# Eight-core decoder layer: attention sums and denominators laid out in PSUM by residues of 4

## The chip, the cores and the metric

The kernel runs on the eight cores of one Trainium2 chip. Each core computes half of one of four prompt sequences (1024 tokens) and 16 tokens of the sampling batch. The cores don't talk to each other. The metric is the device time of the slowest core in microseconds; lower is better.

## The reference, cut to what matters

One layer of a hybrid decoder: a gated feed-forward block, a mixing layer, and a second feed-forward block. The part that is touched here is group A of the mixing layer, an attention of 8 heads with 128 channels, in which every query attends in three dilations at once: the last 128 positions, the last 512 in steps of 4, the last 2048 in steps of 16. The three results are merged by their softmax denominators.

```python
DILATED = ((128, 1), (512, 4), (2048, 16))
q, k, v = qa, ka, va                       # (B, S, 8 heads, 128), q and k normed
for win, dil in DILATED:                   # keys of the query's own residue mod dil
    logits = q . k * HEAD_DIM ** -0.5 + rel_bias[bucket(distance)]   # -inf outside of the window
    m, p = max(logits), exp(logits - m);  s = sum(p);  o = p @ v
out = sum_d exp(m_d - mx) * o_d / sum_d exp(m_d - mx) * s_d          # over the three dilations
```

## The kernel before

**Layout.** Activations are kept transposed, 128 channels on the partitions and tokens along the free dimension. Weights are the stationary operand of most matmuls. The layer runs as `ffn_*("P0")` and `ffn_*("P1")` (the previous and the own half of the sequence), the mixing layer, the output projection, and `ffn_*("P2")`; the matmuls at L618 and L644 are the feed-forward's, those at L1411 and L1390 and L1370 the mixing layer's projections, those at L1861 the output projection's. Each engine has its own program; they meet at counting semaphores only.

**The order of the work.** `mix_plan` writes out by hand one order that all engines follow. First the `v` projections. Then 40 slots of a projection item `z` (sixteen 512-column matmuls at L1411 on TensorE; an eviction at L1597 on VectorE; a square at L535 on ScalarE; its sum at L521 on TensorE; Ln and Exp at L967 and L969; one or two multiplications at L1605 to L1615 on VectorE). From slot 16 on, each slot is followed by three or two attention steps `("a", t)`, so t = 0 to 59 lie in these slots. Then 24 slots of narrower projections (`w` at L1370, `u` at L1390), the spatial gating (`mix`, L1400, evicted at L1581) and the statistics of the output norm (squares of finished heads by ScalarE at L535, their sums by TensorE at L521, `cn` and `cg` on VectorE at L1628 and L1636), with 21 more attention steps strewn in, and the last three steps by themselves.

**An attention step.** The 80 steps are 8 heads of 10 items. An item is 512 columns of scores, a bank of PSUM. Items 0, 1, 6, 7 have dilation 1, items 2, 3, 8, 9 dilation 4 (two residues each), items 4 and 5 dilation 16 (eight residues each). In step t the engines do:

- TensorE (`attn_pe`): scores of item t into a bank (L1711), then the sums of item t-3.
- VectorE (`attn_dve`): scores times the scale plus the bias table of the head, PSUM to SBUF `tmp` (L1781 for dilation 1, L1784 for the others).
- ScalarE (`attn_act`): Exp into the bf16 tile `Pt` (L1805).

There is no maximum: the three dilations add up directly. Each head has two halves of 512 queries; half 0 is summed in bank 4 (O, weighted values) and bank 6 (Dn, denominators), half 1 in banks 5 and 7. These four banks are zeroed by VectorE (L1795, L1796) and then only added to. Column c of these banks is query c of the half. So the sums of an item go:

- dilation 1: L1727 three matmuls (128, 128, 256 columns) of V blocks into contiguous columns of O; L1737 two of 256 columns with ones as weights into contiguous columns of Dn.
- dilation 4: L1727 four matmuls of 128 columns into every fourth column of O; L1737 two of 256 columns, each two residues, into every fourth column of Dn, residue after residue.
- dilation 16, for both halves: L1750 eight matmuls of 32 columns into every sixteenth column of O; L1752 one of 256 columns, eight residues of 32, into Dn.

**The end of a half** (`half_act`, `half_dve`; one step behind the half's last item, that is at t = 9 and 13 of each ten): Ln of Dn into SBUF `rden` (L1816), Exp with scale -1 (L1818), and O times `rden` into the bf16 tile CAT, in token order (L1792). CAT is then read by squares and the output projection. In `out_pe` TensorE waits for the last of the 16 halves, and fills the time with one third of the output projection that doesn't need it.

Banks: in the z slots scores, projections and statistics share banks 0 to 3 in turn, so each waits until the holder four back has been read; from the first `w` on the banks in turn are 0 to 2.

Of the kernel before, what the change touches and what calls it, by code (L numbers as in the profile page):

```python
# [8 lines left out]
AF = mybir.ActivationFunctionType  # L9
ALU = mybir.AluOpType  # L10
# [11 lines left out]
SCALE = 128 ** -0.5  # L22
# [68 lines left out]
def item_parts(t):  # L91


    if t in (0, 1):
        q0, k0 = (0, 7) if t == 0 else (256, 9)
    elif t in (6, 7):
        q0, k0 = (512, 11) if t == 6 else (768, 13)
    if t in (0, 1, 6, 7):
        return [(0, 128, k0 * 128, 1, q0, 1), (128, 128, (k0 + 2) * 128, 1, q0 + 128, 1), (256, 256, (k0 + 1) * 128, 1, q0, 1)]
    if t in (2, 3, 8, 9):  # L100
        out = []
        for i in range(2):
            r = (t % 2) * 2 + i
            half = 0 if t < 4 else 1
            for j, ct in enumerate((1, 2) if half == 0 else (3, 2)):
                out.append((i * 256 + j * 128, 128, ct * 512 + r, 4, half * 512 + r, 4))
        return out
    return [(i * 64, 64, (t - 4) * 8 + i, 16, (t - 4) * 8 + i, 16) for i in range(8)]


class Kernel:
# [1582 lines left out]
    def attn_pe(self, e, t):  # L1694
        if t == 0:
            self.banks.use = [0, 1, 2, 3]
            self.act_before = self.banks.count["act"]
            self.pt_free = {}
            self.n_pt = 0
            e.wait_ge(self.kt_in, 16)  # L1700
        if t < 83:
            if t < 80:
                h = t // 10
                if t % 10 == 0:
                    self.head_wait(e, h)
                    e.wait_ge(self.zn_set, 8 + 4 * (h + 1))
                    if h == 6:
                        e.wait_ge(self.kt2_in, 16)
                ps = self.group(e, ("s", t), "dve")
                for c, n, k0, ks, q0, qs in item_parts(t % 10):  # L1710
                    m = e.matmul(ps[:, c:c + n], lhsT=self.KT[:, h, k0:k0 + 127 * ks + 1:ks], rhs=self.CAT[:, h, q0:q0 + (n - 1) * qs + 1:qs],  # L1711
                                 start=True, stop=True)
                self.complete(m, ("s", t))
            if t >= 3:
                b = t - 3
                h, it = b // 10, b % 10
                i, half = h % 2, 0 if it < 4 else 1
                pt = self.Pt[b % 4]
                if it == 0 or it == 4:
                    e.wait_ge(self.od_zero, 2 * h + half + 1)  # L1720
                e.wait_ge(self.pt_set, b + 1)
                if it not in (4, 5):
                    O, Dn = self.PS[4 + half], self.PS[6 + half]
                    for c, n, k0, ks, q0, qs in item_parts(it):
                        v = self.V1[i][:, k0 // 128 - 7, :] if ks == 1 else self.V4[i][:, k0 // 512 - 1, k0 % 4, :]
                        o = q0 - half * 512
                        m = e.matmul(O[:, o:o + (n - 1) * qs + 1:qs], lhsT=v, rhs=pt[:, c:c + n], start=False, stop=False, skip_group_check=True)  # L1727
                    m.then_inc(self.pt_used, 1)
                    self.n_pt += 1
                    q0 = item_parts(it)[0][4] - half * 512  # L1730
                    for j in range(2):
                        if it in (0, 1, 6, 7):
                            out, src = Dn[:, q0:q0 + 256], pt[:, j * 256:(j + 1) * 256]
                        else:
                            out = Dn.rearrange("p (c r) -> p r c", r=4)[:, q0:q0 + 2, :]
                            src = pt.rearrange("p (r x c) -> p r x c", r=2, x=2)[:, :, j, :]
                        m = e.matmul(out, lhsT=self.ones[1], rhs=src, start=False, stop=False, skip_group_check=True)  # L1737
                    if it == 9:
                        self.complete(m, ("od", h, 1))
                        self.pt_free[b] = (self.psum_full, self.banks.n)  # L1740
                    else:
                        m.then_inc(self.pt_used, 1)
                        self.n_pt += 1
                        self.pt_free[b] = (self.pt_used, self.n_pt)
                else:
                    r0 = (it - 4) * 8
                    for hf in range(2):
                        O, Dn = self.PS[4 + hf], self.PS[6 + hf]
                        for r in range(8):
                            e.matmul(O[:, r0 + r:512:16], lhsT=self.V16[i][:, r0 + r, :], rhs=pt[:, r * 64 + hf * 32:r * 64 + hf * 32 + 32],  # L1750
                                     start=False, stop=False, skip_group_check=True)
                        m = e.matmul(Dn.rearrange("p (c r) -> p r c", r=16)[:, r0:r0 + 8, :], lhsT=self.ones[1],  # L1752
                                     rhs=pt.rearrange("p (r c) -> p r c", r=8)[:, :, hf * 32:hf * 32 + 32], start=False, stop=False, skip_group_check=True)
                        if hf == 0 and it == 5:
                            self.complete(m, ("od", h, 0))
                    m.then_inc(self.pt_used, 1)
                    self.n_pt += 1
                    self.pt_free[b] = (self.pt_used, self.n_pt)

    def attn_dve(self, e, t):  # L1760
        if t == 0:
            e.wait_ge(self.act_freed, self.act_before)
            for half in range(2):
                e.memset(self.PS[4 + half][:, :], 0.0)
                e.memset(self.PS[6 + half][:, :], 0.0).then_inc(self.od_zero, 1)
            for j in range(2):
                e.wait_ge(self.vf_out[j], 64)
                e.wait_ge(self.vbf_out[j], 128)
        if t < 84:
            if t < 80:  # L1770
                h, it = t // 10, t % 10
                pb = self.PB[h % 2]
                if it == 0:
                    self.head_wait(e, h)
                e.wait_ge(self.psum_full, self.banks.full["s", t])
                if t >= 2:
                    e.wait_ge(self.pt_set, t - 1)
                ps, tm = self.bank_of(("s", t)), self.tmp[t % 2]
                if it in (0, 1, 6, 7):
                    c = B_1A if it == 0 else B_1B  # L1780
                    e.scalar_tensor_tensor(out=tm, in0=ps, scalar=SCALE, in1=pb[:, c:c + 512], op0=ALU.mult, op1=ALU.add).then_inc(self.dve_freed, 1)  # L1781
                else:
                    r, c, n = (8, B_16, 64) if it in (4, 5) else (2, B_4A if it < 4 else B_4B, 256)
                    e.scalar_tensor_tensor(out=tm.rearrange("p (r c) -> p r c", r=r), in0=ps.rearrange("p (r c) -> p r c", r=r), scalar=SCALE,  # L1784
                                           in1=pb[:, c:c + n].unsqueeze(1).to_broadcast([128, r, n]), op0=ALU.mult, op1=ALU.add).then_inc(self.dve_freed, 1)
            for half, lag in ((0, 9), (1, 13)):
                if t >= lag and (t - lag) % 10 == 0 and (t - lag) // 10 < 8:
                    self.half_dve(e, (t - lag) // 10, half)

    def half_dve(self, e, h, half):  # L1790
        e.wait_ge(self.den_set, 2 * h + half + 1)
        e.tensor_tensor(out=self.CAT[:, h, half * 512:half * 512 + 512], in0=self.PS[4 + half][:, :], in1=self.rden[half], op=ALU.mult).then_inc(self.half_set, 1)  # L1792
        if h < 7:
            e.wait_ge(self.half_set, 2 * h + half + 1)
            e.memset(self.PS[4 + half][:, :], 0.0)  # L1795
            e.memset(self.PS[6 + half][:, :], 0.0).then_inc(self.od_zero, 1)  # L1796
# [13 lines left out]
    def half_act(self, e, h, half):  # L1810
# [2 lines left out]
        else:  # L1813
            e.wait_ge(self.half_set, 2 * h + half - 1)
        e.wait_ge(self.psum_full, self.banks.full["od", h, half])
        e.activation(out=self.rden[half], in_=self.PS[6 + half][:, :], func=AF.Ln).then_inc(self.den_ln, 1)  # L1816
        e.wait_ge(self.den_ln, 2 * h + half + 1)
        e.activation(out=self.rden[half], in_=self.rden[half], func=AF.Exp, scale=-1.0).then_inc(self.den_set, 1)  # L1818

# [133 lines left out]
    return np.where(dist < max_exact, dist, large).astype(np.int32)  # L1953


def make_in_maps(inputs):
    f = lambda k: np.asarray(inputs[k], np.float32)
    cont = np.ascontiguousarray
# [62 lines left out]
    i = key[:, None]  # L2021
    for h in range(8):
# [8 lines left out]
        for half in range(2):  # L2031
# [3 lines left out]
                m16[:64] = NEG  # L2035
            a, c = J[1]
            a4, c4 = J[4]
            pb[half, h] = np.concatenate([c if half else no, a, a, c, c, a, a, c, c4 if half else no, a4, c4, m16], axis=1)

    cwk, cwv, cmk, cmv = f("cache_win_k")[0], f("cache_win_v")[0], f("cache_mem_k")[0], f("cache_mem_v")[0]  # L2040
    maps = []
# [56 lines left out]
```

## Time and profile before

| what | us |
|---|---|
| timed runs | 3589.20 and 3851.83 |
| their median | 3720.51 |
| profiled execution, its own time | 3588.2 |
| its span, slowest core (core 4) | 3586.7 |
| spans of the eight cores | 3572.8 to 3586.7 |
| granted TensorE clock, mean of a core | 0.993 to 0.996 |

The two timed runs lie far apart, and the median of two is the middle between them; the profiled execution agrees with the lower one. The rows below are of core 4, in microseconds from the start of its span. PE is TensorE's matmuls, PEld its weight loads, DVE VectorE, ACT ScalarE, POOL GpSimd. A matmul's length holds its way through the array, so that neighbours overlap; what one costs is the distance from its start to the next start.

### The profile page before, as it was taken

What the parts mean: (1) busy time and instruction counts of PE and PEld (TensorE: products, weight loads), DVE (VectorE), ACT (ScalarE), POOL (GpSimd) and SP (SyncE); (2) the same over time, 40 slices, a digit from 0 to 9 for tenths busy, and PEclk for the clock granted to TensorE, in tenths of its full rate; (3) what the DMA queues carried; (4) which work ended last, traced back from release to release, by engine and by line L of the source; (5) the groups of instructions that cost most, each with busy time, mean ns of one, the idle gap of its engine ahead of it and who ended that gap; (6) DMA issues with size and microseconds to landing.
All of it is one profiled execution on the core that took longest, in us unless ns stands there. A gap on an engine that the chain in (4) does not pass through costs nothing.

```text
span 3586.7 us, 58410 instructions; the slowest of 8 cores (3572.8 to 3586.7 us)
## 1 busy us (share of the span) xinstructions
PE 3506.3 (98%) x22564; PEld 2147.1 (60%) x22708; DVE 1384.5 (39%) x2536; ACT 681.8 (19%) x1278; POOL 291.0 (8%) x559
## 2 busy tenths in 40 slices
PE   7999999999999999999999999998999999999999
PEld 3666666666667444444444465665666666666666
DVE  3434333333332334333323322666644343333333
ACT  3111000000365000101000155553430000000000
POOL 0101000000000111021111000000000001000000
PEclk9999999999999999999999999999999999999999
DMA  6745535353644666468675567453454435353435
GB/s 149 124 80 94 106 57 94 60 89 55 128 124 97 115 119 108 83 117 136 113 128 89 97 174 175 113 134 82 102 110 74 82 60 94 62 87 68 80 60 131
DMA packets 139835, 363.25 MB, mean 101 GB/s; under 512 B 38032, under 2 KB 66064, under 8 KB 116528
## 3 DMA queue, kind: packets, MB, share of 16 engines
q0 software_dynamic: 78912, 278.96, 45.5%
q1 hardware_dynamic: 60656, 80.55, 7.1%
q8 instruction: 190, 3.11, 0.4%
q14 instruction: 77, 0.63, 0.1%
HBM read 604.93 MB, written 33.46 MB: 178 GB/s over the span
## 4 chain that ended last, share of the span: by engine, by line
PE 93%; DMA 3%; DVE 1%; issue 1%; ACT 1%; SPq 0%; DVEq 0%; ACTq 0%; POOL 0%; POOLq 0%
PE ps L618 51%; PE ps L644 25%; PE ps L1861 3%; PE ps L1411 3%; PE ps L1370 2%; PE ps L937 2%; PE ps L906 2%; PE ps L521 1%; DMA arena<-xpT 1%; PE ps L1711 1%; DMA arena<-w1d 1%; PE ps L1390 1%; DMA arena<-ctile 1%; DMA arena<-w1gu 0%; PE ps L1727 0%
## 5 line engine op out<-in xcount | busy, mean ns | idle before, releaser
L618 PE MATMUL ps<-arena 128*128 128x347 bf16 (+2 forms) x11200 | 1863.7, 329 | 10.7 <-DMA arena<-w1gu 5.1
L618 PEld LDWEIGHTS ps<-arena 128*128 128x128 bf16 x11264 | 1102.1, 98 | 758.9 <-issue 11.3
L644 PE MATMUL ps<-arena 128*128 128x347 bf16 (+2 forms) x5596 | 948.8, 329 | 8.2 <-DMA arena<-w1d 4.6
L644 PEld LDWEIGHTS ps<-arena 128*128 128x128 bf16 x5632 | 550.2, 98 | 381.8 <-issue 11.6
L718 DVE SCALAR_TENSOR_TENSOR arena<-ps,arena 128x347 f32<-128x347 f32 (+2 forms) x768 | 431.6, 562 | 535.7 <-PE ps L644 534.3
L668 ACT ACTIVATE arena<-arena 128x347 f32<-128x347 f32 (+2 forms) x352 | 185.4, 527 | 2267.3 <-DVE arena L703 2267.2
L703 DVE TENSOR_TENSOR arena<-ps,arena 128x347 f32<-128x347 f32 (+2 forms) x352 | 197.9, 562 | 720.3 <-PE ps L618 714.7
L708 DVE TENSOR_TENSOR arena<-arena,ps 128x347 bf16<-128x347 f32 (+2 forms) x352 | 197.1, 560 | 292.2 <-PE ps L618 287.9
L705 DVE TENSOR_TENSOR arena<-arena 128x347 f32<-128x347 f32 (+2 forms) x352 | 198.4, 564 | 271.9 <-ACT arena L668 271.9
L535 ACT ACTIVATE arena<-arena 128x347 bf16<-128x347 f32 (+5 forms) x339 | 171.8, 522 | 189.7 <-DVE arena L1597 73.0
L1411 PE MATMUL ps<-arena 128*128 128x512 bf16 x618 | 142.2, 379 | 1.2
L521 PE MATMUL ps<-arena 128*128 128x346 bf16 (+3 forms) x322 | 103.3, 339 | 39.4 <-ACT arena L535 36.6
L744 POOL DMA_DIRECT2D arena<-w1d x192 | 101.5, 534 | 415.2 <-PE ps L644 396.9
L732 POOL DMA_DIRECT2D arena<-w1gu x88 | 47.2, 537 | 961.7 <-PE ps L618 788.3
L573 ACT ACTIVATE arena<-arena 128x512 bf16<-128x512 f32 (+2 forms) x160 | 101.8, 636 | 116.3 <-DVE arena L1921 69.4
L1861 PE MATMUL ps<-arena 128*128 128x347 bf16 (+1 forms) x768 | 120.8, 312 | 0.0
L1411 PEld LDWEIGHTS ps<-arena 128*128 128x128 bf16 x640 | 62.5, 98 | 72.2 <-issue 1.6
L1861 PEld LDWEIGHTS ps<-arena 128*128 128x128 bf16 x768 | 75.5, 98 | 38.8 <-issue 0.4
L1370 PE MATMUL ps<-arena 128*128 128x256 bf16 x768 | 88.4, 276 | 2.1 <-ACT arena L573 1.7
L1370 PEld LDWEIGHTS ps<-arena 128*128 128x128 bf16 x768 | 75.8, 99 | 13.6 <-issue 3.2
L521 PEld LDWEIGHTS ps<-arena 128*128 128x128 bf16 x339 | 33.5, 99 | 74.1 <-issue 56.7
L732 POOL DMA_DIRECT2D arena<-w2gu x44 | 23.2, 528 | 656.8 <-PE ps L618 598.8
(179 smaller groups left out, 1392.0 us busy)
## 6 DMA issues: line engine op xcount, KB each, us to landing
arena<-w1gu POOLq DMA_DIRECT2D x88, 1024.0 KB, 8.7
arena<-w2gu POOLq DMA_DIRECT2D x44, 1024.0 KB, 7.9
arena<-win POOLq DMA_DIRECT2D x36, 1024.0 KB, 9.2
arena<-w1d POOLq DMA_DIRECT2D x128, 256.0 KB, 5.3
arena<-ctile POOLq DMA_DIRECT2D x80, 256.0 KB, 6.0
arena<-w2d POOLq DMA_DIRECT2D x64, 256.0 KB, 5.0
arena<-w1d POOLq DMA_DIRECT2D x64, 192.0 KB, 4.6
hscr<-arena SPq DMA_DIRECT2D x16, 520.0 KB, 5.3
```

The lines of the kernel that those rows point to most:

```text
L521: m = e.matmul(ps[:, :n], lhsT=self.ones[ones_n], rhs=self.sq[s % 3][:, :n], start=first, stop=last)
L535: e.activation(out=self.sq[s % 3][:, :n], in_=src, func=AF.Square).then_inc(self.sq_full, 1)
L618: m = e.matmul(ps[:, :n], lhsT=self.WP[q % 4][:, k * NCH + ko, :], rhs=XN[:, ko, t0:t0 + n], start=(ko == 0), stop=(ko == NCH - 1))
L644: m = e.matmul(ps[:, :n], lhsT=WD[d % 4][:, k, :], rhs=ACTB[:, k, t0:t0 + n], start=(k == 0), stop=(k == gn - 1))
L668: e.activation(out=sg[:, :n], in_=sg[:, :n], func=AF.Silu).then_inc(self.silu_set, 1)
L703: e.tensor_tensor(out=sg[:, :n], in0=self.bank_of(gate)[:, :n], in1=rst[:, t0:t0 + n], op=ALU.mult).then_inc(self.dve_freed, 1)
L705: e.tensor_tensor(out=sg[:, :n], in0=sg[:, :n], in1=rst[:, t0:t0 + n], op=ALU.mult).then_inc(self.sgm_set, 1)
L708: e.tensor_tensor(out=self.ACTB[p][:, f - g0, t0:t0 + n], in0=sg[:, :n], in1=self.bank_of(up)[:, :n], op=ALU.mult).then_inc(self.dve_freed, 1)
L718: e.scalar_tensor_tensor(out=self.R[:, m, t0:t0 + n], in0=self.bank_of(d)[:, :n], scalar=0.5, in1=self.R[:, m, t0:t0 + n], op0=ALU.mult, o ...
L1370: m = e.matmul(ps[:, 0:256], lhsT=XN[:, ko, b * 128:(b + 1) * 128], rhs=self.WR[q % 4][:, ko, :], start=(ko == 0), stop=(ko == NCH - 1))
L1411: m = e.matmul(ps, lhsT=self.WR[q % 4][:, ko, (h % 2) * 128:(h % 2) * 128 + 128], rhs=XN[:, ko, t0:t0 + n], start=(ko == 0), stop=(ko == N ...
L1861: mm = e.matmul(ps[:, :n], lhsT=self.WR[q % 4][:, ko, (m % 2) * 128:(m % 2) * 128 + 128], rhs=self.CAT[:, ko, t0:t0 + n], start=(ko == chu ...
```

## The change

The four banks of sums get another order. Column 128 r + c now holds the query 4 c + r of the half, so that each residue of 4 is a contiguous block.

- Dilation 4 writes contiguous blocks of 128 (O) and 256 (Dn) columns.
- Dilation 1 writes a quarter of its columns into each block. For that its P must be in residue order too: within each 256 columns VectorE reads the scores with step 4 and writes `tmp` without, as two instructions of 256 columns instead of one of 512. Its bias tables come from the host in that order. Matmuls read P and write O and Dn in four runs of 32 or 64 columns.
- Dilation 16 writes 32 columns with step 4 instead of 16.
- Ln and the multiplication at a half's end read O and Dn across the blocks (a jump of 128 columns between neighbours, then back), and write in token order as before.

```diff
+def sums_of(ps, dil, i, n):
+
+
+    if dil == 1:
+        return ps.rearrange("p (r c) -> p r c", r=4)[:, :, 32 * i:32 * (i + n)]
+    return ps[:, 128 * i:128 * (i + n)]
...
                     for c, n, k0, ks, q0, qs in item_parts(it):
                         v = self.V1[i][:, k0 // 128 - 7, :] if ks == 1 else self.V4[i][:, k0 // 512 - 1, k0 % 4, :]
-                        o = q0 - half * 512
-                        m = e.matmul(O[:, o:o + (n - 1) * qs + 1:qs], lhsT=v, rhs=pt[:, c:c + n], start=False, stop=False, skip_group_check=True)
+                        if dil == 1:
+                            q = (q0 - half * 512) // 128
+                            src = pt[:, c // 256 * 256:c // 256 * 256 + 256].rearrange("p (r c) -> p r c", r=4)
+                            src = src[:, :, c % 256 // 4:(c % 256 + n) // 4]
+                        else:
+                            q, src = q0 % 4, pt[:, c:c + n]
+                        m = e.matmul(sums_of(O, dil, q, n // 128), lhsT=v, rhs=src, start=False, stop=False, skip_group_check=True)
...
-                            out, src = Dn[:, q0:q0 + 256], pt[:, j * 256:(j + 1) * 256]
+                            out = sums_of(Dn, 1, (q0 - half * 512) // 128, 2)
+                            src = pt[:, j * 256:(j + 1) * 256].rearrange("p (r c) -> p r c", r=4)
                         else:
-                            out = Dn.rearrange("p (c r) -> p r c", r=4)[:, q0:q0 + 2, :]
+                            out = sums_of(Dn, 4, q0 % 4, 2).rearrange("p (r c) -> p r c", r=2)
...
-                            e.matmul(O[:, r0 + r:512:16], lhsT=self.V16[i][:, r0 + r, :], rhs=pt[:, r * 64 + hf * 32:r * 64 + hf * 32 + 32],
+                            e.matmul(O.rearrange("p (s c b) -> p b s c", s=4, b=4)[:, (r0 + r) // 4, (r0 + r) % 4, :], lhsT=self.V16[i][:, r0 + r, :], rhs=pt[:, r * 64 + hf * 32:r * 64 + hf * 32 + 32],
                                      start=False, stop=False, skip_group_check=True)
-                        m = e.matmul(Dn.rearrange("p (c r) -> p r c", r=16)[:, r0:r0 + 8, :], lhsT=self.ones[1],
+                        m = e.matmul(Dn.rearrange("p (s c b) -> p b s c", s=4, b=4)[:, r0 // 4:r0 // 4 + 2], lhsT=self.ones[1],
...
-                    e.scalar_tensor_tensor(out=tm, in0=ps, scalar=SCALE, in1=pb[:, c:c + 512], op0=ALU.mult, op1=ALU.add).then_inc(self.dve_freed, 1)
+                    for j in range(0, 512, 256):
+                        x = e.scalar_tensor_tensor(out=tm[:, j:j + 256].rearrange("p (r c) -> p r c", r=4),
+                                                   in0=ps[:, j:j + 256].rearrange("p (c r) -> p r c", r=4), scalar=SCALE,
+                                                   in1=pb[:, c + j:c + j + 256].rearrange("p (r c) -> p r c", r=4), op0=ALU.mult, op1=ALU.add)
+                    x.then_inc(self.dve_freed, 1)
...
-        e.tensor_tensor(out=self.CAT[:, h, half * 512:half * 512 + 512], in0=self.PS[4 + half][:, :], in1=self.rden[half], op=ALU.mult).then_inc(self.half_set, 1)
+        e.tensor_tensor(out=self.CAT[:, h, half * 512:half * 512 + 512].rearrange("p (c r) -> p c r", r=4),
+                        in0=self.PS[4 + half].rearrange("p (r c) -> p c r", r=4), in1=self.rden[half].rearrange("p (c r) -> p c r", r=4),
+                        op=ALU.mult).then_inc(self.half_set, 1)
...
-        e.activation(out=self.rden[half], in_=self.PS[6 + half][:, :], func=AF.Ln).then_inc(self.den_ln, 1)
+        e.activation(out=self.rden[half].rearrange("p (c r) -> p c r", r=4), in_=self.PS[6 + half].rearrange("p (r c) -> p c r", r=4),
+                     func=AF.Ln).then_inc(self.den_ln, 1)
```

## Rows read from the trace of the kernel before

**Rows 1.** The page: busy time by engine; the chain that ended last.
```profile
PE 3506.3 (98%) x22564; PEld 2147.1 (60%) x22708; DVE 1384.5 (39%) x2536; ACT 681.8 (19%) x1278; POOL 291.0 (8%) x559
...
PE 93%; DMA 3%; DVE 1%; issue 1%; ACT 1%; SPq 0%; DVEq 0%; ACTq 0%; POOL 0%; POOLq 0%
```

**Rows 2.** Busy us by stretch: length, engines (instructions), PEclk, DMA share, GB/s.
```profile
2250.00:2404.00 154.00, 150.91 (x1085) 97.59 (x1102) 91.76 (x150) 87.34 (x148) 3.17 (x6) 1.00 0.49 123
2404.00:2503.00 99.00, 85.62 (x636) 60.93 (x638) 64.56 (x126) 40.77 (x90) 2.11 (x4) 0.96 0.39 89
2503.00:2530.00 27.00, 18.86 (x116) 12.39 (x116) 12.77 (x25) 15.21 (x32) 0.00 (x0) 0.69 0.00 1
```

**Rows 3.** TensorE's waits, 2250 to 2404: us in total, times, longest.
```profile
PE ps L1711 <- DVE arena L1597: 1.3, 5, 0.4
PE ps L521 <- DVE arena L1781: 0.8, 1, 0.8
```

**Rows 4.** TensorE's waits, 2404 to 2530, first and last of eight.
```profile
PE ps L521 <- ACT arena L535: 15.2, 8, 5.7
...
PE ps L1390 <- DVE arena L1784: 0.3, 1, 0.3
```

**Rows 5.** Timeline of TensorE, 2330 to 2345: start, length, line, shapes, count.
```profile
2335.13 0.40 PE L1727 MATMUL ps<-arena 128*128 128x128 bf16 x3
2335.37 0.38 PE L1737 MATMUL ps<-arena 128*128 128x256 bf16 x2
2335.59 1.15 PE L1711 MATMUL ps<-arena 128*128 128x64 bf16 x8
...
2342.77 0.60 PE L1727 MATMUL ps<-arena 128*128 128x128 bf16 x4
2343.17 0.64 PE L1737 MATMUL ps<-arena 128*128 128x256 bf16 x2
2343.60 0.43 PE L1711 MATMUL ps<-arena 128*128 128x128 bf16 x3
2343.86 0.40 PE L1750 MATMUL ps<-arena 128*128 128x32 bf16 x8
2344.09 0.38 PE L1752 MATMUL ps<-arena 128*128 128x256 bf16 x1
2344.27 0.44 PE L1750 MATMUL ps<-arena 128*128 128x32 bf16 x8
2344.54 0.38 PE L1752 MATMUL ps<-arena 128*128 128x256 bf16 x1
```

**Rows 6.** Timeline of TensorE, 2495 to 2530 (in brackets idle time, and who ended it).
```profile
2505.03 0.83 PE L521 MATMUL ps<-arena 128*128 128x347 bf16 x2 [5.67 <-ACT arena L535]
...
2522.47 1.14 PE L1737 MATMUL ps<-arena 128*128 128x256 bf16 x2
2523.33 1.14 PE L1727 MATMUL ps<-arena 128*128 128x128 bf16 x4
```

**Rows 7.** VectorE by line and shape, 1600 to 2530: busy us, mean ns, idle before.
```profile
L1781 DVE SCALAR_TENSOR_TENSOR arena<-ps,arena 128x512 f32<-128x512 f32 x32 | 21.4, 683 | 7.2 <-ACT arena L1805 4.2 <-PE ps L1711 2.9
...
L1792 DVE TENSOR_TENSOR arena<-ps,arena 128x512 bf16<-128x512 f32 x16 | 11.1, 691 | 35.9 <-ACT arena L1818 35.9
...
L1557 DVE TENSOR_REDUCE arena<-arena 128x2 f32<-128x256 f32 x16 | 6.7, 420 | 1.6
...
L1223 DVE TENSOR_REDUCE arena<-ps 128x256 f32<-128x512 f32 x2 | 1.4, 682 | 0.0
L1234 DVE TENSOR_REDUCE arena<-ps 128x32 f32<-128x96 f32 x4 | 1.0, 250 | 1.8 <-PE ps L1145 1.8
```

**Rows 8.** Timeline of VectorE, 2500 to 2530.
```profile
2503.05 1.27 DVE L1784 SCALAR_TENSOR_TENSOR arena<-ps,arena 128x512 f32<-128x512 f32 x2
```

**Rows 9.** Timeline of ScalarE, 2499 to 2530.
```profile
2499.78 0.58 ACT L1816 ACTIVATE arena<-ps 128x512 f32<-128x512 f32 x1
...
2525.42 0.60 ACT L1816 ACTIVATE arena<-ps 128x512 f32<-128x512 f32 x1 [2.28 <-PE ps L1737]
```

More of the change, by code:

```diff
@@ L1723, in attn_pe @@
                     O, Dn = self.PS[4 + half], self.PS[6 + half]
+                    dil = 1 if it in (0, 1, 6, 7) else 4
                     for c, n, k0, ks, q0, qs in item_parts(it):
                         v = self.V1[i][:, k0 // 128 - 7, :] if ks == 1 else self.V4[i][:, k0 // 512 - 1, k0 % 4, :]
-                        o = q0 - half * 512
-                        m = e.matmul(O[:, o:o + (n - 1) * qs + 1:qs], lhsT=v, rhs=pt[:, c:c + n], start=False, stop=False, skip_group_check=True)
+                        if dil == 1:
[5 more added lines that the diff above has]
+                        m = e.matmul(sums_of(O, dil, q, n // 128), lhsT=v, rhs=src, start=False, stop=False, skip_group_check=True)
                     m.then_inc(self.pt_used, 1)
                     self.n_pt += 1
-                    q0 = item_parts(it)[0][4] - half * 512
+                    q0 = item_parts(it)[0][4]
                     for j in range(2):
-                        if it in (0, 1, 6, 7):
-                            out, src = Dn[:, q0:q0 + 256], pt[:, j * 256:(j + 1) * 256]
+                        if dil == 1:
+                            out = sums_of(Dn, 1, (q0 - half * 512) // 128, 2)
+                            src = pt[:, j * 256:(j + 1) * 256].rearrange("p (r c) -> p r c", r=4)
                         else:
-                            out = Dn.rearrange("p (c r) -> p r c", r=4)[:, q0:q0 + 2, :]
+                            out = sums_of(Dn, 4, q0 % 4, 2).rearrange("p (r c) -> p r c", r=2)
                             src = pt.rearrange("p (r x c) -> p r x c", r=2, x=2)[:, :, j, :]
@@ L1749, in attn_pe @@
                         for r in range(8):
-                            e.matmul(O[:, r0 + r:512:16], lhsT=self.V16[i][:, r0 + r, :], rhs=pt[:, r * 64 + hf * 32:r * 64 + hf * 32 + 32],
+                            e.matmul(O.rearrange("p (s c b) -> p b s c", s=4, b=4)[:, (r0 + r) // 4, (r0 + r) % 4, :], lhsT=self.V16[i][:, r0 + r, :], rhs=pt[:, r * 64 + hf * 32:r * 64 + hf * 32 + 32],
                                      start=False, stop=False, skip_group_check=True)
-                        m = e.matmul(Dn.rearrange("p (c r) -> p r c", r=16)[:, r0:r0 + 8, :], lhsT=self.ones[1],
-                                     rhs=pt.rearrange("p (r c) -> p r c", r=8)[:, :, hf * 32:hf * 32 + 32], start=False, stop=False, skip_group_check=True)
+                        m = e.matmul(Dn.rearrange("p (s c b) -> p b s c", s=4, b=4)[:, r0 // 4:r0 // 4 + 2], lhsT=self.ones[1],
+                                     rhs=pt.rearrange("p (b s c) -> p b s c", b=2, s=4)[:, :, :, hf * 32:hf * 32 + 32], start=False, stop=False, skip_group_check=True)
                         if hf == 0 and it == 5:
@@ L1953, in _rel_bucket, with order @@
     return np.where(dist < max_exact, dist, large).astype(np.int32)
+def order(n, m):
+    return np.arange(n).reshape(n // m, m).T.reshape(-1)
 def make_in_maps(inputs):
@@ L2037, in make_in_maps @@
             a4, c4 = J[4]
-            pb[half, h] = np.concatenate([c if half else no, a, a, c, c, a, a, c, c4 if half else no, a4, c4, m16], axis=1)
+            pairs = [np.concatenate(x, axis=1)[:, order(256, 4)] for x in ((c if half else no, a), (a, c), (c, a), (a, c))]
+            pb[half, h] = np.concatenate(pairs + [c4 if half else no, a4, c4, m16], axis=1)
     cwk, cwv, cmk, cmv = f("cache_win_k")[0], f("cache_win_v")[0], f("cache_mem_k")[0], f("cache_mem_v")[0]
```

## The prediction, before the changed kernel was run

> **What bounds the kernel now.** I read the page first. TensorE is busy for 3506.3 of 3586.7 us and 93% of the chain that ended last is TensorE's own [rows 1]; the reader is to see that nothing counts here but what TensorE does, or what it waits for. Then I cut out the attention, the only part that the change touches, from 2250 us (just behind its first step) to 2530 us, and asked for the busy time by stretch. The three stretches differ [rows 2]. In the first (154 us, a projection's sixteen 512-column matmuls between every two or three attention steps) TensorE is busy for 150.9 us, VectorE for only 91.8 and ScalarE for 87.3. In the second (99 us, narrower matmuls in between) TensorE is busy for 85.6. In the last (27 us, almost nothing in between) for 18.9, at a granted clock of 0.69, so for much of it at 1.2 GHz instead of 2.4. The waits say the same: in the first stretch 2.1 us of waiting on other engines in all [rows 3], in the other two 20.8 us over the eight rows, 15.2 of them for the squares that ScalarE makes (the first and the last stand there) [rows 4]. So a microsecond of TensorE saved in the first stretch comes off the time, and one saved later only where no chain of DVE and ACT ends behind it.
>
> Then the attention's matmuls one after the other. Names are the code's: an item is one step's 512 columns; items 0, 1, 6, 7 have dilation 1, items 2, 3, 8, 9 dilation 4, items 4, 5 dilation 16. The rows give starts and lengths, and a matmul's length holds the pipe's filling; the cost is the distance from one start to the next.
>
> **What the write step costs.** Dilation 4 now: four 128-column matmuls of L1727 start at 2342.77, two 256-column ones of L1737 at 2343.17, and the scores of the step behind it at 2343.60 [rows 5]. From 2342.77 to 2343.60 is 0.83 us, and the first score matmul behind it is late by another 0.04 (of 0.26 us for the three scores, 0.22 are their 512 columns at the rate below). That is 0.87 us for 1024 columns, 0.85 ns a column. Dilation 1, same columns, contiguous outputs: 2335.13 to 2335.37 for L1727 and to 2335.59 for L1737 [rows 5]; the latter is 0.22 us for 512 columns, 0.43 ns a column, and both are 0.44 us. In both cases L1727 reads P as one contiguous run and its weights as contiguous V, and differs only in the output: step 4 against step 1. So a step-4 write into PSUM halves the rate, and the item loses 0.43 us. Half of it is in the O matmuls, half in the Dn matmuls.
>
> **The change, part by part.**
> (1) Dilation 4: O goes to one block of 128 and Dn to one of 256 contiguous columns. 4 items in each of 8 heads are 32, each 0.43 us cheaper. By the plan, with scores of step t ahead of the sums of step t-3, 22 of them lie in the first stretch and 10 behind it; of these seven run at the full clock and three at the half, where the two L1737 take 0.86 us (2522.47 to 2523.33) instead of the 0.43 from 2343.17 to 2343.60, so twice 0.43 us are in it [rows 5, 6]. Gross: 22 x 0.43 = 9.5; 7 x 0.43 = 3.0; 3 x 0.86 = 2.6; 15.1 us in all, which is the most the change can give.
> (2) Dilation 16: step 16 becomes step 4. The eight 32-column matmuls of L1750 take from 2343.86 to 2344.09, 29 ns each; the 256-column one of L1752 0.18 us, and the L1750 group behind it 0.27 instead of 0.23, together 0.22 us or 0.85 ns a column, the price of step 4 [rows 5]. Both steps cost double, so nothing changes: 0. The ends are 0 (step 4 priced as the row of dilation 4) and, were step 4 in runs of 32 back at full rate, -0.11 us on each of the 32 L1752, -3.5; I take 0, by the dilation-4 row.
> (3) Dilation 1: reads and writes become four runs of 32 or 64 columns with a jump between. No row has runs of 32 written contiguously. The near end is the contiguous rate, 0. The far end is L1752, which reads P in eight runs of 32 and costs double, although its output step alone accounts for that: +0.43 us an item. I take 0, because inside a run every write is beside the last, which is what the two items above differ in. The far end is the rival below.
> (4) L1781: one 512-column instruction becomes two of 256, reading PSUM with step 4. A 512-column one takes 683 ns [rows 7], two back to back 1.27 us [rows 8], so 0.09 overlaps; 256 columns less are 0.26 us less (682 of L1223 against 420 of L1557), so 0.42 each [rows 7]. Two are 0.84 - 0.09 = 0.75, +0.07 us an item, 32 items, 2.2 us of VectorE. In the first stretch VectorE is idle for 62 of 154 us [rows 2], so it is hidden; if that cover went, the 23 items of dilation 1 there would cost 1.6. What the step itself costs: the nearest row is L1234, which reads 96 PSUM values with an inner step of 32, in 250 ns; contiguous ones would be 420 - 160 x 1.02 = 257 [rows 7]. So the step is free: I take 0. The upper end is a second cycle per element, +0.53 us an item.
> (5) L1792 reads PSUM with an outer walk over columns and an inner jump of 128 (16 instructions, 691 ns now [rows 7]), L1816 the same on ScalarE (16, 0.58 us) [rows 9]. VectorE: 0 by the same row. No ScalarE row reads with a step; the ends are 0 and all of its length again, +0.58 us. I take 0, since VectorE's row is the nearest. Of the 16, those at 2499.78 and 2525.42 have TensorE waiting soon behind them [rows 9]: 2 x 0.58 at worst.
> (6) The bias tables only have another order in memory: same bytes, 0. No semaphore, DMA or queue is touched.
>
> The Trainium skill, page "Vector Engine (DVE) Microarchitecture Reference", section 5.2 (SBUF access granule), says that a stream which hops every element costs 1.7 to 2.5 ns a column instead of 1.05. By it, if it held for PSUM, (4) would be +0.35 to +0.75 us an item; the L1234 row speaks against that here.
>
> **What is kept.** First stretch: 9.5, less some 0.7 for bank waits that grow (the five on L1597 and the one on L1781 of [rows 3], when TensorE comes 0.4 to 0.9 us earlier to the fourth next bank). Second: of 3.0 I keep 1.5, since the squares and banks that TensorE waits for are at the end of chains of which part starts with TensorE and part not. Third: the first of the three items runs into the 5.67 us wait that ends at 2505.03 [rows 6] and gives nothing; the other two, the ones whose L1727 and L1737 run up to 2523.33 and right behind it, stand ahead of the last Ln, nothing waits between them, and give 1.7. The split of L1781 costs 0.3 behind the first stretch. Sum: 9.5 - 0.7 + 1.5 + 1.7 - 0.3 = 11.7 us. The profiled execution's own time is 3588.2 us (span 3586.7): 3588.2 - 11.7 = **3576.5 us**. The two timed runs are 3589.2 and 3851.83, and their median, 3720.51, is only the middle between them; the sum stands against the former, which the profiled one agrees with.
>
> **Rivals.**
> *Short runs cost what a step costs (the other side).* Place: L1727 and L1737 of dilation 1. Price: 0.43 us on 32 items, 23 of them in the first stretch: +9.9 against -9.5 there, about even later (9 against 10), +1.0 for waits and the split of L1781: 3588.2 + 1 = 3589 us, slower by a hair; with later items fully paid 3592. It decides from 0.39 us an item on. For it: L1752's 8 runs of 32 run at half rate. Against: so do L1727's single runs of 128, with the same factor. The Trainium skill's page "PSUM — Partial Sum Buffer", Specifications (TRN2), has PSUM lines of 8 bytes and says that "any non-contiguous AP slows matmuls significantly"; taken at its word it is this rival, while lines of two values would charge only at the ends of a run.
> *The saving turns into waits.* If the first stretch is paced by the loop of projection, VectorE, ScalarE and statistics, and not by TensorE, bank waits eat half of the 9.5: 3588.2 - 4.7 - 1.5 = 3582 us. For it: the six waits of [rows 3] are on VectorE. Against: they are 2.1 us in 154.
> *Reading PSUM with a step is slow on DVE and ACT.* +0.53 on L1781 and L1792, +0.58 on L1816. VectorE in the first stretch 92 + 23 x 0.6 + 10 x 0.5 = 111 of 154 us, still hidden apart from some 1.5 us of bank waits; behind it 9 items, 6 halves, perhaps 5 us exposed: 3576.5 + 6.5 = 3583 us.
> *The edit does not do what it says*: contiguous blocks but another limit, such as the weight load. Against: the dilation-1 items load weights of the same shape and run at 0.43 ns a column. It would be 3588; under 2 in 100, and held in the first rival.
>
> **How the numbers follow.** Forecast 0.75, short runs 0.08, waits 0.09, slow reads 0.08. The likeliest's own range is 3568 to 3584: it is bounded by 15.1 plus (2)'s 3.5 below and half of the gain above, and the two undisturbed times of this program (3588.2, 3589.2) differ by 1 us. The 80% range is 3565 to 3592. Faster or slower by over 2% (72 us; about what a measurement of this kernel can tell from no change) is out of reach of every case above, since all L1727 and L1737 matmuls together cost 32 x 0.87 + 32 x 0.44 = 42 us: 0.01 each, within 2% 0.98.
>
> **What would show it.** Right: in dilation-4 items the distance L1727 to the next L1711 falls from 0.83 to 0.44 us, and that of dilation-1 items stays at 0.46; L1752's stays at 0.18; the new L1781 halves take 0.42 us each; L1792 and L1816 stay at 0.69 and 0.58; waits in the first stretch stay under 4 us; everything behind the attention comes about 12 us earlier. Wrong: dilation-1 items at 0.85 us, halves above 0.5 us, or a first stretch as long as before with more idle TensorE.

## The result, and the profile after

The changed kernel takes 3584.88 us (median of all 27 runs) against 3589.19 (of 26); the ratio is 0.9983, with an interval of 0.9975 to 0.9991, so 6 us less with 3 to 9 left open. Runs in which one half of the chip had a lower clock are in these two medians but in no ratio, and the medians without them are 3582.2 and 3588.4. A second set (e9) gave 0.9980 (0.9969 to 0.9992). The forecast was 11.7 us less. The slowest core's span fell from 3586.7 to 3577.2, but cores differ: the first attention score starts between 2233 and 2249 us, by core, before and after, so most of that spread lies ahead of the attention. All rows from here on are therefore of core 4, as those of before, and I compare stretches of it that begin and end with the same matmul.

The change's own terms first. TensorE's timeline of the changed kernel (start, length, line, shapes, count); L1741 is what was L1727, L1752 what was L1737, L1765 and L1767 the dilation-16 pair:

```profile
2312.33 0.38 PE L1741 MATMUL ps<-arena 128*128 128x128 bf16 x4
2312.55 0.38 PE L1752 MATMUL ps<-arena 128*128 128x256 bf16 x2
2312.77 0.38 PE L1719 MATMUL ps<-arena 128*128 128x128 bf16 x3
2312.99 0.40 PE L1765 MATMUL ps<-arena 128*128 128x32 bf16 x8
2313.22 0.38 PE L1767 MATMUL ps<-arena 128*128 128x256 bf16 x1
2313.39 0.44 PE L1765 MATMUL ps<-arena 128*128 128x32 bf16 x8
...
2319.43 0.40 PE L1741 MATMUL ps<-arena 128*128 128x128 bf16 x3
2319.67 0.38 PE L1752 MATMUL ps<-arena 128*128 128x256 bf16 x2
2319.89 3.62 PE L1419 MATMUL ps<-arena 128*128 128x512 bf16 x15
```

A dilation-4 item, 2312.33 to 2312.77, is 0.44 us (0.83 and 0.04 behind it in [rows 5]), so 0.43 less. A dilation-1 item, now written in four runs, is still 0.46 (2319.43 to 2319.89). Dilation 16 is as before, 0.23 and 0.17. VectorE and ScalarE by line and shape (busy us, mean ns | idle before), same kernel, first in the stretch with the wide projections, then for ScalarE up to 2530:

```profile
L1797 DVE SCALAR_TENSOR_TENSOR arena<-ps,arena 128x256 f32<-128x256 f32 x48 | 17.5, 415 | 4.9 <-ACT arena L1826 4.9
...
L1811 DVE TENSOR_TENSOR arena<-ps,arena 128x512 bf16<-128x512 f32 x10 | 6.9, 692 | 23.9 <-ACT arena L1840 23.9
```

```profile
L1837 ACT ACTIVATE arena<-ps 128x512 f32<-128x512 f32 x16 | 9.3, 579 | 0.6 <-PE ps L1752 0.6
```

Halves of 415 ns (0.42 expected), the multiplication at 692 (691 in [rows 7]), Ln at 579 ns (0.58 in [rows 9]): reading PSUM with a step of 4 (VectorE) or with jumps of 128 columns (both engines) costs nothing that these rows show. So each part costs what was forecast, and the question is where the rest went. TensorE from its first attention score to the first narrow projection, which is the first stretch of the prediction, before and after (timelines, start first; of each kernel the beginning, then the end):

```profile
2248.22 1.07 PE L1711 MATMUL ps<-arena 128*128 128x128 bf16 x10
...
2404.88 1.36 PE L1370 MATMUL ps<-arena 128*128 128x256 bf16 x11 [0.40 <-DVE arena L1784]
```

```profile
2246.55 1.07 PE L1719 MATMUL ps<-arena 128*128 128x128 bf16 x10
...
2398.54 0.71 PE L1378 MATMUL ps<-arena 128*128 128x256 bf16 x5 [0.40 <-DVE arena L1803]
```

156.7 us became 152.0 (to within 0.05 us on all eight cores of both): 4.7 less, where 22 items gave 9.5 and I had kept 8.8. By the same reading the rest of the attention, up to the output projection's first matmul (2525.03 before, 2515.71 after), went from 120.2 to 117.2, 3.0 less, where I had kept 1.5 + 1.7 - 0.3 = 2.9. In all 7.7 us on this core. This second part varies more, from 119.1 to 120.2 us over the cores before and from 116.5 to 117.2 after (to 118.9 in e9, the changed kernel again). The end of the attention in TensorE's timeline, before (beside [rows 6]) and after:

```profile
2521.08 0.83 PE L521 MATMUL ps<-arena 128*128 128x346 bf16 x2 [3.06 <-ACT arena L535]
...
2525.03 4.38 PE L1861 MATMUL ps<-arena 128*128 128x347 bf16 x24
```

```profile
2513.38 0.83 PE L529 MATMUL ps<-arena 128*128 128x346 bf16 x2 [3.62 <-ACT arena L543]
2514.00 0.63 PE L1741 MATMUL ps<-arena 128*128 128x128 bf16 x4
...
2515.71 4.07 PE L1883 MATMUL ps<-arena 128*128 128x347 bf16 x24
```

The last two items, at the half clock, take 1.71 us (2514.00 to 2515.71), 0.86 each; in [rows 6] the two Dn matmuls of one of them alone took that. TensorE's waits in the first stretch of the changed kernel (us, times, longest) name who took the difference:

```profile
PE ps L1719 <- DVE arena L1605: 3.4, 5, 0.8
PE ps L1419 <- ACT arena L975: 1.4, 5, 0.3
PE ps L529 <- DVE arena L1797: 0.8, 1, 0.8
PE ps L1719 <- DVE arena L1797: 0.2, 1, 0.2
```

In [rows 3] the first was 1.3, and the second wasn't there. Both come once a head. (The view counts from the end of the matmul before, which it models; from start to start, as below, each of these stalls is some 0.2 us longer.) The timeline of all engines of the changed kernel at one such place:

```profile
2349.02 0.69 DVE L1811 TENSOR_TENSOR arena<-ps,arena 128x512 bf16<-128x512 f32 x1 [2.08 <-ACT arena L1840]
2349.37 0.38 PE L529 MATMUL ps<-arena 128*128 128x512 bf16 x1
...
2349.96 0.48 DVE L1816 MEMSET ps<- 128x512 f32 x1 [0.25 <-PE ps L529]
...
2350.50 0.48 DVE L1817 MEMSET ps<- 128x512 f32 x1
2350.69 0.38 PE L1752 MATMUL ps<-arena 128*128 128x256 bf16 x2
2350.89 0.67 DVE L1605 TENSOR_TENSOR arena<-ps,arena 128x512 f32<-128x512 f32 x1
...
2351.71 0.63 PE L1719 MATMUL ps<-arena 128*128 128x128 bf16 x4 [0.64 <-DVE arena L1605]
2351.71 0.63 ACT L543 ACTIVATE arena<-arena 128x512 bf16<-128x512 f32 x1 [2.80 <-DVE arena L1605]
...
2352.25 0.67 ACT L975 ACTIVATE arena<-ps,arena 128x512 f32<-128x512 f32 x1
...
2353.07 1.24 PE L1419 MATMUL ps<-arena 128*128 128x512 bf16 x5 [0.28 <-ACT arena L975]
```

The projection is done when L529 starts, at 2349.37. VectorE ends the half (L1811), zeroes its two banks (L1816, L1817), and only then evicts the projection (L1605, from 2350.89). The third scores of the slot want that bank, and TensorE, which is ready for them at 2350.69 + 0.22 = 2350.91, starts them at 2351.71: 0.80 us. ScalarE's square of the same projection waits for L1605 too; the Ln of the statistics (L975) stands behind the square and frees the bank that the next projection takes: 2352.41 + 0.22 = 2352.63 against 2353.07, 0.44 us. (Each pair of numbers is the start of the Dn pair plus its 512 columns; the one at 2352.41 stands in the same timeline.) The same place in the kernel before, TensorE alone:

```profile
2355.62 0.64 PE L1737 MATMUL ps<-arena 128*128 128x256 bf16 x2
2356.48 0.63 PE L1711 MATMUL ps<-arena 128*128 128x128 bf16 x4 [0.22 <-DVE arena L1597]
...
2357.34 0.64 PE L1737 MATMUL ps<-arena 128*128 128x256 bf16 x2
2357.84 1.46 PE L1411 MATMUL ps<-arena 128*128 128x512 bf16 x6
```

There the two stalls were 2356.48 - 2355.62 - 0.43 = 0.43 us and 2357.84 - 2357.34 - 0.43 = 0.07. Both grew by 0.37, and what grew them are items 8 and 9, one ahead of each: of the 0.43 us that each saved, 0.37 were spent within a microsecond.

### The profile page after: what moved, and what is told of

It reads as the page before. It is cut to its first block, busy times and chain, and to the rows that moved or that the text cites. A ratio compares the mean times of both kernels' runs of the same rounds, so it can differ in the third digit from the quotient of the medians.

```text
span 3577.2 us, 58586 instructions; the slowest of 8 cores (3564.9 to 3577.2 us)
## 1 busy us (share of the span) xinstructions
PE 3499.1 (98%) x22708; PEld 2137.0 (60%) x22708; DVE 1385.8 (39%) x2568; ACT 682.0 (19%) x1278; POOL 291.0 (8%) x559
## 4 chain that ended last, share of the span: by engine, by line
PE 93%; DMA 2%; DVE 2%; issue 1%; ACT 1%; SPq 0%; DVEq 0%; ACTq 0%; POOL 0%; POOLq 0%
PE ps L626 51%; PE ps L652 25%; PE ps L1883 3%; PE ps L1419 3%; PE ps L1378 2%; PE ps L945 2%; PE ps L914 2%; PE ps L529 1%; DMA arena<-w1d 1%; DMA arena<-xpT 1%; PE ps L1398 1%; PE ps L1719 1%; DMA arena<-w1gu 0%; ACT arena L975 0%; DVE arena L1605 0%
## 5 line engine op out<-in xcount | busy, mean ns | idle before, releaser
L529 PE MATMUL ps<-arena 128*128 128x347 bf16 (+3 forms) x339 | 110.2, 344 | 41.4 <-ACT arena L543 39.2
L529 PEld LDWEIGHTS ps<-arena 128*128 128x128 bf16 x339 | 33.3, 98 | 76.4 <-issue 58.9
```

The costliest lines, as they stand in the source:

```text
L529: m = e.matmul(ps[:, :n], lhsT=self.ones[ones_n], rhs=self.sq[s % 3][:, :n], start=first, stop=last)
```

## The experiments

Theory A: these two stalls, which were there before in a smaller size, took the missing 4 us (five heads of 2 x 0.37 are 3.7), because VectorE's order, not TensorE's work, sets when the two banks come free. Theory B: the split of the scaling into two instructions did it. Theory C: TensorE itself pays somewhere.

**e1 and e10, the zeroing of half 0's banks one step later**, on the changed kernel:

```diff
     def attn_dve(self, e, t):
...
+            if t >= 10 and t % 10 == 0:
+                self.zero_dve(e, t // 10 - 1, 0)
...
     def half_dve(self, e, h, half):
...
-        if h < 7:
+        if half == 1:
+            self.zero_dve(e, h, 1)
+
+    def zero_dve(self, e, h, half):
+        if h < 7:
             e.wait_ge(self.half_set, 2 * h + half + 1)
             e.memset(self.PS[4 + half][:, :], 0.0)
             e.memset(self.PS[6 + half][:, :], 0.0).then_inc(self.od_zero, 1)
```

> The changed kernel, but VectorE zeroes the banks of a head's half 0 one attention step later (behind the scores of item 10h+10, so behind the eviction of the next projection, not ahead of it). Theory A (the two zeroings stand ahead of the eviction L1605 whose bank the third scores of the slot need, and ahead of the square and Ln that free the next projection's bank; TensorE, now faster, waits there): the stalls of 0.80 and 0.44 us per head vanish in about six heads; the first stretch (first attention step to the first narrow projection) goes from 152.0 to 144.5-146.5 us, the time down by 5 to 7 us. Theory B (the split of the dilation-1 scaling into two instructions holds VectorE up): no change, 152.0. Theory C (the loss is spread over TensorE itself, run lengths in PSUM): no change.

TensorE's waits in the stretch, in the later run of this kernel (e10), and the timeline of all engines at the same place of a head:

```profile
PE ps L529 <- DVE arena L1797: 0.8, 1, 0.8
PE ps L1378 <- DVE arena L1803: 0.4, 1, 0.4
PE ps L1719 <- DVE arena L1797: 0.2, 1, 0.2
```

```profile
2334.64 0.69 DVE L1813 TENSOR_TENSOR arena<-ps,arena 128x512 bf16<-128x512 f32 x1 [2.09 <-ACT arena L1846]
2334.99 0.38 PE L529 MATMUL ps<-arena 128*128 128x512 bf16 x1
...
2335.26 0.69 DVE L1605 TENSOR_TENSOR arena<-ps,arena 128x512 f32<-128x512 f32 x1
...
2336.31 0.38 PE L1752 MATMUL ps<-arena 128*128 128x256 bf16 x2
2336.53 0.63 PE L1719 MATMUL ps<-arena 128*128 128x128 bf16 x4
...
2337.22 0.38 PE L1752 MATMUL ps<-arena 128*128 128x256 bf16 x2
2337.45 3.61 PE L1419 MATMUL ps<-arena 128*128 128x512 bf16 x16
```

145.8 us (2266.66 to 2412.48 in e1, 2235.90 to 2381.69 in e10). L1605 starts 0.27 us behind the end of the projection instead of 1.52, both stalls are gone (2336.31 + 0.22 is 2336.53, and 2337.22 + 0.22 is 2337.44), and the stretch lost 6.2 us, the five heads' 0.80 + 0.44. Two of e10's eight cores show 147.5 us instead. On one of them (core 1) the granted clock over the first 14 us of the stretch is 0.88, where core 4 has 1.00: for some 3 us TensorE ran at the lower of its two levels, 1.2 GHz. Both cores had waited for VectorE just before (0.86 and 0.83 us), so why one fell and the other didn't is open. Cores with this 1.6 us more turn up below as well; what I compare is the stretch without it. The whole was timed in e10:

> e1's kernel once more, for its ratio: first stretch 145.8 us as in e1. Theory A: 5 to 8 us under e9, ratio to the kernel before 0.996-0.9975.

0.9958 of the kernel before (0.9943 to 0.9972), beside 0.9980 of the changed kernel on the same chip, some 8 us, at the upper end of the 5 to 8 expected. Theory A holds for the larger part; by B or C alone nothing would have changed. The changed kernel's expectation for that set:

> The changed kernel once more, on the chip of the run behind it. All theories: 0.9983 of the kernel before, about 3584 us, first stretch 152.0.

0.9980 (0.9969 to 0.9992), first stretch 152.0 again.

**e3, the same edit on the kernel before.**

> The kernel before with the same later zeroing as in e1. Theory A: its smaller stalls (0.43 and 0.06 us per head) vanish: the first stretch goes from 156.7 to about 153.8 us, and then e1 and e3 differ by the whole 22 x 0.43 = 9.4 us. Theories B and C: no change, 156.7.

The stretch went from 156.7 to 154.4 us (2250.95 to 2405.33), 2.3 less where 2.9 was expected; the ratio is 0.9986 (0.9974 to 0.9998). (Four of the eight cores show 156.0 instead; on core 5, one of them, the granted clock over the first 16 us is 0.89.) So the same two zeroings cost 2.3 us with the stepped writes and 6.2 with the contiguous writes, and without them in the way the write change is worth 154.4 - 145.8 = 8.6 us, nearly the 9.5 that its items give, and the 8.8 that I had kept. So of the 4.8 us that the changed kernel lacks (9.5 - 4.7), 6.2 - 2.3 = 3.9 are the zeroings' and 0.9 are left.

**e2 and e8, the split.** e2 was to scale a dilation-1 item in one instruction again (expected: 151.7 to 152.0 us by A, 148 to 150 by B). It gave no result: in the new order one instruction for both blocks of 256 would need three dimensions beside the partitions, and it has two; so the split can't be taken back alone. Instead, in e8, dilations 4 and 16 were split as well.

```diff
-                    r, c, n = (8, B_16, 64) if it in (4, 5) else (2, B_4A if it < 4 else B_4B, 256)
-                    e.scalar_tensor_tensor(out=tm.rearrange("p (r c) -> p r c", r=r), in0=ps.rearrange("p (r c) -> p r c", r=r), scalar=SCALE,
-                                           in1=pb[:, c:c + n].unsqueeze(1).to_broadcast([128, r, n]), op0=ALU.mult, op1=ALU.add).then_inc(self.dve_freed, 1)
+                    r, c, n = (4, B_16, 64) if it in (4, 5) else (1, B_4A if it < 4 else B_4B, 256)
+                    for j in range(0, 512, 256):
+                        x = e.scalar_tensor_tensor(out=tm[:, j:j + 256].rearrange("p (r c) -> p r c", r=r), in0=ps[:, j:j + 256].rearrange("p (r c) -> p r c", r=r), scalar=SCALE,
+                                                   in1=pb[:, c:c + n].unsqueeze(1).to_broadcast([128, r, n]), op0=ALU.mult, op1=ALU.add)
+                    x.then_inc(self.dve_freed, 1)
```

> The changed kernel with the scalings of dilations 4 and 16 split in two as well, so 48 more splits of +0.07 us on VectorE. It stands in for taking the one split away. Theory A: the splits behind the awaited eviction do little: first stretch 152.0-152.6 us. Theory B (the split is what ate the gain): 33 more splits there cost as the first 23 did, so the first stretch grows by 3 us or more, to 155.

The stretch is 153.0 us: 1.0 us more for 35 more splits, outside of both expectations, and nearer to A's. The wait for L1605 grew from 3.4 to 4.0, so splits do lengthen VectorE's queue where it matters. Scaled to the change's 24 splits there (L1797 runs 48 times) that is 0.7 us, an estimate, since the splits stand at other places; it would be most of the 0.9 that e1 and e3 leave. I had put it at nothing there. Theory B as the main cause falls, as a small part it stays.

**e5 and e6, Ln ahead of the square.** ScalarE's order of the two was swapped (with two waits added on VectorE that the swap makes necessary), alone and with e1's edit.

```diff
+        order = list(self.plan)
+        for k in range(1, len(order)):
+            if order[k - 1][0] == "z" and order[k][0] == "st":
+                order[k - 1], order[k] = order[k], order[k - 1]
-        for kind, i in self.plan:
+        for kind, i in order:
```

> The changed kernel, but ScalarE does the Ln and Exp of a slot's statistics ahead of the square of the slot's projection (its Ln frees the bank that the next projection takes). Theory A: only the second stall per head (0.44 us, projection behind Ln) goes, the first (0.80) stays: first stretch 149-150 us. If the bank of the statistics were not what the projection waits for: 152.0.

> The changed kernel with the later zeroing of e1 and the Ln ahead of the square of e5. Theory A: as e1 or up to 1 us less in the first stretch, 144-146 us, since the later zeroing takes away both stalls; the time 5 to 8 us under the changed kernel, about 3572 to 3578 us.

Alone: 149.2 to 149.3 us on six of the eight cores, as expected (149 to 150), and 150.9 on cores 0 and 4, where the granted clock over the first 16 us is 0.89 (1.00 on core 5). The profiled execution took 3574.1 us. Its waits in the stretch on core 4 keep the first of the two and lack the second, as theory A has it:

```profile
PE ps L1726 <- DVE arena L1611: 3.4, 5, 0.8
PE ps L529 <- DVE arena L1805: 0.7, 1, 0.7
```

With both edits the stretch is 145.1 us. What I had not expected: the wide projections ahead of the attention, the same loop without its steps, went from 75.7 us (2170.84 to 2246.55 in the changed kernel) to 72.3 (2157.90 to 2230.20 in e5) by the swap. In them TensorE had waited 2.8 us, four times, for another of ScalarE's instructions, the Exp at L1505, and with the swap no wait is left; I did not try this by itself. The kernel with both takes 0.9937 of the one before (0.9922 to 0.9951), about 3568 us, under the 3572 to 3578 expected, and is the fastest of the study.

**e4, dilation 4 written with step 4 again**, all else of the change kept. O and Dn of these items then land in wrong columns, so what the attention sums up is not the reference's; the work is the same.

```diff
-                        m = e.matmul(sums_of(O, dil, q, n // 128), lhsT=v, rhs=src, start=False, stop=False, skip_group_check=True)
+                        m = e.matmul(sums_of(O, dil, q, n // 128) if dil == 1 else O[:, q:q + 509:4], lhsT=v, rhs=src, start=False, stop=False, skip_group_check=True)
...
-                            out = sums_of(Dn, 4, q0 % 4, 2).rearrange("p (r c) -> p r c", r=2)
+                            out = Dn.rearrange("p (c r) -> p r c", r=4)[:, q0 % 4:q0 % 4 + 2, :]
```

> The changed kernel, but the dilation-4 items write O and Dn with step 4 again (the sums then land in wrong columns; work and count are the same). Everything else of the change stays: runs of 32, the split, the reads with a step. If the contiguous dilation-4 writes are all that the change gains: the first stretch is back at 156.5-157.5 us, items at 0.87 us. If something else of it gains or costs: below 156 or above 158 us.

156.8 us on six of the eight cores, against 156.7 before, and the items are at their old price: from 2343.04 over 2343.43 to 2343.87 in the timeline, 0.83 us. The other two have 158.3 and 158.5, with a granted clock of 0.89 over the first 16 us. The whole, one execution, took 3591.0 us, beside 3590.6 at the least for the kernel before on the same chip. So the gain is that of these writes; the rest of the change neither gains nor costs more than 0.1 us as long as they are slow.

**e7, what a write's form costs.** The O matmuls of item 3 write with step 2, those of item 8 contiguously from an odd column, those of item 9 in runs of two columns with a period of four; again sums in wrong columns.

```diff
+def form_of(ps, it, q):
+    if it == 3:
+        return ps[:, 256 * (q // 2) + q % 2:256 * (q // 2) + q % 2 + 255:2]
+    if it == 8:
+        return ps[:, 128 * q + 1:128 * q + 129] if q == 0 else ps[:, 128 * q - 1:128 * q + 127]
+    return ps[:, 256 * (q // 2):256 * (q // 2) + 256].rearrange("p (c b) -> p c b", b=4)[:, :, 2 * (q % 2):2 * (q % 2) + 2]
```

> Measures the price of a write's form in PSUM: the changed kernel, but the O matmuls (128 columns, four per item) of item 3 write with step 2, those of item 8 contiguously from an odd column, those of item 9 in 64 runs of two columns with a period of four (sums of these items then land in wrong columns). Theory P (PSUM takes pairs of neighbours: what counts is the number of pairs that a write touches): step 2 at 109 ns a matmul as step 4, the odd start within 1 ns of 54, runs of two at 54. Theory Q (any pattern with jumps is slow): runs of two at 109 as well. Theory R (the price grows with the step): step 2 cheaper than 109.

Timelines of TensorE: items 2 and 3, then 8, then 9; the distance from L1749 (O) to L1760 (Dn) is the price of four matmuls:

```profile
2287.41 0.41 PE L1749 MATMUL ps<-arena 128*128 128x128 bf16 x4
2287.65 0.38 PE L1760 MATMUL ps<-arena 128*128 128x256 bf16 x2
...
2288.09 0.60 PE L1749 MATMUL ps<-arena 128*128 128x128 bf16 x4
2288.49 0.42 PE L1760 MATMUL ps<-arena 128*128 128x256 bf16 x2
...
2300.34 0.39 PE L1749 MATMUL ps<-arena 128*128 128x128 bf16 x4
2300.57 0.38 PE L1760 MATMUL ps<-arena 128*128 128x256 bf16 x2
...
2302.23 0.41 PE L1749 MATMUL ps<-arena 128*128 128x128 bf16 x4
2302.47 0.38 PE L1760 MATMUL ps<-arena 128*128 128x256 bf16 x2
```

Contiguous 0.24, step 2 0.40 (and the rest of it behind, as in [rows 5]), odd start 0.23, runs of two 0.24. Step 2 costs as much as step 4 does (0.40 in [rows 5]); 64 runs of two cost nothing. So theory P holds against Q and R: in these forms the price goes by the pairs of neighbouring columns that a write touches, not by its jumps. Runs of two that start on an odd column, which would touch twice the pairs, were not tried. The Trainium skill's page "PSUM — Partial Sum Buffer" (Specifications (TRN2)) gives lines of 8 bytes, two such columns, which agrees; the sentence beside it, that any non-contiguous pattern slows matmuls significantly, doesn't hold here: runs of two take the 0.24 us of contiguous ones.

## Why the prediction was right, and where its size was off

The time moved in the forecast direction, and 3582.2 us lies in the likeliest case's own range of 3568 to 3584 (the median of all runs, 3584.88, only in the wide one). The gain was about half of the forecast (6 us timed, 7.7 on core 4, 11.7 forecast), so the range held because its upper end was set at half of the gain; the cost of the writes was right, and what was kept of it was not.

- *The price of a stepped write*, 0.43 us an item: right, 0.43 (e4 puts it back and gets the old stretch).
- *Dilation 16 unchanged*, *runs of 32 free*, *PSUM read with a step free*: right, each to within 0.01 us. The rivals "short runs" and "slow reads" fall with it; e7 shows even runs of two free. By the timeline of before, four items behind the first stretch ran at the half clock and not three: the one from 2506.09 to 2507.71 us, 1.62, was overlooked. That adds 0.4 us to the gross, none of it to what was kept.
- *Kept in the first stretch*: this is the term that was off. I put 0.7 us for bank waits that grow; 9.5 - 4.7 = 4.8 were lost, 3.9 of them to the two zeroings (e1, e3). The sign that I had set for it, waits under 4 us in this stretch, was missed: the four rows above add up to 5.8. The two rows of waits had been read as their lengths, 2.1 us in 154, and so as small. I should have asked of each what it stands behind: the eviction L1597 stood behind two zeroings and a multiplication, and item 8's saving lies between the end of the projection and that wait, item 9's between it and the next bank. Each of the two stalls took 0.37 of the 0.43 us saved ahead of it, because its end was set by VectorE's order and not by TensorE. The rival "the saving turns into waits" had this mechanism, its half of 9.5, and a time of 3582 us, which is what was measured; I gave it 9 in 100. My reason against it, "they are 2.1 us in 154", weighed the waits by their length.
- *Hidden split of L1781*: put at nothing in the first stretch; e8 makes it some 0.7 us, an estimate, and e1 and e3 together leave 0.9 for it and everything else.
- *Behind the first stretch*: 2.9 kept, 3.0 measured on core 4. The last two dilation-4 items and the L521 pair ahead of them went from 3.95 us (2521.08 to 2525.03) to 2.33, 1.6 less where 1.7 was kept; the part ahead of them lost 1.4, the wait of 3.06 us in it grown to 3.62, where 1.5 - 0.3 was kept. The 1.5 was half of 3.0 by judgement, and e9's core 4 needs 118.9 us for the same part instead of 117.2, so that this fit is luck in part.
- *Everything behind the attention about 12 us earlier*: 9.3 us on core 4 (2525.03 to 2515.71), and 1.7 of that lay ahead of the first attention score.
- The 1.6 us or so between 7.7 on core 4 and 6 timed lie within the interval of 3 to 9 and were not followed up.

## What to carry to other kernels

Let TensorE write PSUM in pairs of neighbours at least (e7's began on even columns), and leave the step to the engine that reads. When the bound engine gets faster, look in the old trace for each wait that is already there, ask in which engine's program order the releaser stands and behind what, and price the saving ahead of that wait at zero until the order is changed. Bank clearing had no hurry here: put it behind the evictions that others wait for.

## What was not expected of the hardware

That runs of two columns are as fast as one run of 128 (0.24 us for four matmuls in both cases), while step 2 costs as much as step 4 (0.40), and step 4 as much as step 16 (0.17 and 0.18 us for the 256 columns of dilation 16's Dn matmul). And that a stepped write's price is passed on in part: the first matmul behind two stepped writes starts 0.04 us late, the first stepped write behind contiguous writes is 0.04 short ([rows 5]: 0.26 instead of 0.22, and 0.40 instead of 0.44), as if some columns were held in between.
